# Expert up products as three one-pass products of tiles split in two parts

## The chip, the cores and the metric

The kernel runs on one core of a Trainium2 chip. The metric is the device time of one execution in microseconds (us). A core has a matrix engine (PE, with its weight loads listed apart as PEld), a vector engine (DVE), a scalar engine (ACT), GpSimd (POOL), a queue engine for transfers (SP), and 16 DMA engines that move data between the memory and the on-chip SBUF.

## The reference

A trunk of two layers over 512 tokens of width 1024, in float32. Each layer runs four mixers side by side (a state-space scan, a gated linear recurrence, a delta-rule recurrence and a sparse attention) and then an expert layer of product keys. What matters here is the expert layer: for each token and each of 8 heads, 16 of 16384 experts are chosen by the 16 best sums of two key scores; every chosen expert e gives `gate * gelu(u_e . x) * v_e`, and these are summed over the 128 picks of a token. `x` is the normalised hidden state, `u` and `v` are rows of 1024 numbers of two tables.

## The kernel before

The expert layer (`peer`) of one layer has three stages: `norm_and_transpose` (the normalised tokens, turned so that the width lies on the partitions, as a rounded part `x_hi` and a rest `x_lo`; beside them the last 256 tokens in full float32, `peer_x_late`), `query_and_rank` (the queries as three products hi*hi, lo*hi, hi*lo, then the scores and their ranking on DVE) and `experts`.

`experts` treats the tokens in two ways. Of the first two blocks of 128 tokens (SPARSE) the chosen rows are gathered: a step is one pick of 128 tokens, 256 steps in all; POOL gathers 128 rows of u and v (L1917) into one of 7 row slots, DVE takes the dot product with x (`dot`, L2113), ACT the GELU, DVE adds the scaled row to the hidden state 4 steps later (`add_row`, L2130), and the slot is gathered anew. The first 48 steps are summed on PE instead, by diagonals that POOL makes (L1925). The last two blocks (DENSE, 256 tokens) go through all 16384 experts as 128 tiles of 128: an up product of a tile of `peer_ut` (`with_u`, L1975, 8 matmuls of 256 columns in full float32), GELU on ACT (L2051), a multiplication by the gates on DVE (`gate_tile`, L2150), and a down product (`with_v`, L1995, 4 matmuls of 512 columns). The gates come from one-hot products in 64 quads (L2105, L2058, L1964, L2067), go out to memory and come back in chunks of 8 tiles.

The order is written out by hand in beats. Each engine goes through the same beats at its own pace, and semaphores alone tie them. Beats 0 to 81 choose the picks of three blocks (`choose_chunk`, in pieces on DVE) and spread the quads; meanwhile 18 up products are made ahead (`RUN_AHEAD`). From beat 82 (`TILES_AT`) there is one down product and one up product in each beat, and 204 of the 256 steps are spread over these 128 beats, 1.594 in each. DVE has the last block's choosing in beats 82 to 93. An up tile lies in one of 4 quarters of `k.xT` and is loaded by SP as soon as the product four tiles before is done; the down tiles have a ring of 4. SP, ACT, DVE and POOL each work strictly in the order written.

Of the kernel before, what the change touches and what calls it, by code (L numbers as in the profile page):

```python
# [123 lines left out]
def norm_and_transpose(nc, k, gain, hi, lo, weights, layer_tile, beside, late=None):  # L124


    ON_DVE = (2, 4, 6)
    with stage(nc, "weights_in", "beside_in", "zeroed", "squares", "dve_squares", "variance", "deviation", "inverse", "scaled", "turned",
               "hi_done", "late_act", "late_dve", "lo_done") as (block, s):
# [9 lines left out]
        if late is None:  # L139
            @block.gpsimd  # L140
            def _(pool):
                nc.gpsimd.memset(k.cols[:, :, 0:LEAD], 0.0).then_inc(s["zeroed"], 1)

        @block.scalar
        def _(act):
# [8 lines left out]
            for b in range(DB):  # L154
                act.wait_ge(s["turned"], b + 1)
                nc.scalar.activation(hi[:, b, :], k.bank[b][:, :], ACT.Copy, scale=k.vec[:, gain + b:gain + b + 1]).then_inc(s["hi_done"], 1)
                if late is not None and b not in ON_DVE:
                    nc.scalar.activation(late[:, b, :], k.bank[b][:, SEQ - late.shape[2]:], ACT.Copy,
                                         scale=k.vec[:, gain + b:gain + b + 1]).then_inc(s["late_act"], 1)

        @block.vector
        def _(dve):
# [12 lines left out]
            for b in range(DB):  # L175
                dve.wait_ge(s["hi_done"], b + 1)
                if late is not None and b not in ON_DVE:
                    dve.wait_ge(s["late_act"], b + 1 - len([c for c in ON_DVE if c < b]))
                nc.vector.scalar_tensor_tensor(out=lo[:, b, :], in0=k.bank[b][:, :], scalar=k.vec[:, gain + b:gain + b + 1],
                                               in1=hi[:, b, :].bitcast(F32), op0=ALU.mult, op1=ALU.subtract).then_inc(s["lo_done"], 1)  # L180
                if late is not None and b in ON_DVE:
                    nc.vector.tensor_scalar(late[:, b, :], k.bank[b][:, SEQ - late.shape[2]:], k.vec[:, gain + b:gain + b + 1], None,
                                            ALU.mult).then_inc(s["late_dve"], 1)
# [1478 lines left out]
def query_and_rank(nc, k, p, A, l, x_hi, x_lo, w_hi, w_lo):  # L1662

    tiles = 2 * HEADS
    with stage(nc, "tile_done", "q_out", "scores", "ranked", "dve_done", "hi_done", "lo_done", "gain_in", "x_ready",
# [12 lines left out]
        def _(act):  # L1678
# [6 lines left out]
            for n in range(tiles):  # L1685
# [5 lines left out]
                nc.scalar.copy(p.q[:, n % 2, :], k.bank[n % 4][:, :]).then_inc(s["q_out"], 1)  # L1691

# [144 lines left out]
def experts(nc, k, p, A, l):  # L1837
# [3 lines left out]
    with stage(nc, "dve_done", "shifted", "exps", "indexed", "chosen", "turned", "kept", "hot1", "hot2", "hot1_act", "spread", "copied",  # L1841
               "stored0", "stored1", "stored2", "stored3", "u_done", "gelus_u", "gated", "v_done", "dots", "gelus", "early_gelus", "early_coefs", "diagonals", "coefs", "summed", "early_in", "late_in", "y_added",
               "g_in0", "g_in1", *[f"u_in{n}" for n in range(U_RING)], *[f"v_in{n}" for n in range(V_RING)]) as (block, s):
# [4 lines left out]
        u_raw = k.xT[:, :, :].rearrange("p b t -> p (b t)").rearrange("p (n c) -> p n c", n=U_RING)  # L1848
# [26 lines left out]
        def _(sp):  # L1875
            def load_u(j):
                if j >= U_RING:
                    sp.wait_ge(s["u_done"], j - U_RING + 1)
                sp.dma_start(u_raw[:, j % U_RING, :], A["peer_ut"][bass.ds(l * TILES + j, 1), :, :]
                             .rearrange("a p c -> (a p) c")).then_inc(u_in[j % U_RING], 16)  # L1880
# [13 lines left out]
            for j in range(RUN_AHEAD + U_RING - 1):  # L1894
# [15 lines left out]
        def _(pool):  # L1910
# [37 lines left out]
        def _(pe):  # L1948
# [77 lines left out]
        def _(act):  # L2026
# [34 lines left out]
            def copy_quad(q):  # L2061
# [275 lines left out]
```

## Time and profile before

| | us |
|---|---|
| median of 3 runs (3700.8 to 3709.95) | 3701.93 |
| profiled execution, its own time | 3708.06 |
| its span, first to last instruction | 3706.4 |
| PE busy in the span | 3231.5 |
| DVE busy | 2383.5 |
| POOL busy | 905.5 |
| ACT busy | 807.4 |

Most of the time passes in the two expert layers; in the first layer `experts` lasts from 678 to 1840 us. Line numbers (L1975) are those of the program before. A group of rows gives how often an instruction ran, its mean duration, and what ended the idle time of its engine before it. GB/s is what all 16 DMA engines moved.

### The profile page before, as it was taken

How to read it: one execution, taken by the hardware profiler on the slowest of the kernel's cores; microseconds unless marked ns; L12 is line 12 of the kernel's file. 1: busy time of each engine (PE TensorE's matmuls, PEld its weight loads, DVE VectorE, ACT ScalarE, POOL GpSimd, SP SyncE). 2: the span in 40 equal slices, each digit the busy share in tenths (PEclk: the TensorE clock that was granted, in tenths of full speed). 3: DMA queues.
4: the chain of work that ended last, by engine and by line, in shares of the span. 5: the costliest groups of instructions: out<-in, count | busy, mean ns of one | idle time of the engine just before them, and what ended most of it. 6: DMA issues, size and time to landing. Idle time of an engine off the chain costs nothing. (4 is left out here: it accounts for less than half of the span.)

```text
span 3706.4 us, 40405 instructions
## 1 busy us (share of the span) xinstructions
PE 3231.5 (87%) x13500; PEld 2267.4 (61%) x13500; DVE 2383.5 (64%) x5198; ACT 807.4 (22%) x2020; POOL 905.5 (24%) x868
## 2 busy tenths in 40 slices
PE   7959879598799999999788589795987999999996
PEld 6737667465466666666266467584654666666652
DVE  4665346987776666666646553469886766666665
ACT  2433322156200000000033333221561000000000
POOL 0012203246322222222200231031462222222222
PEclk9969679799899999999989796897998999999998
DMA  3100112379999999999731010124799999999996
GB/s 118 46 1 2 72 57 75 142 242 374 358 417 416 417 417 414 416 416 402 288 104 38 1 43 31 60 71 153 258 395 350 417 417 416 417 414 414 415 401 276
DMA packets 235344, 943.34 MB, mean 255 GB/s; under 512 B 19584, under 2 KB 85632, under 8 KB 164864
## 3 DMA queue, kind: packets, MB, share of 16 engines
q0 software_dynamic: 73728, 536.90, 35.6%
q1 hardware_dynamic: 95360, 370.31, 26.4%
q10 hardware_dynamic: 66048, 33.56, 3.0%
q8 instruction: 106, 1.74, 0.2%
q14 instruction: 102, 0.84, 0.1%
HBM read 904.52 MB, written 35.65 MB: 254 GB/s over the span
## 5 line engine op out<-in xcount | busy, mean ns | idle before, releaser
L1975 PE MATMUL bank<-peer_x_late,xT 128*128 128x256 f32 x4096 | 941.3, 384 | 95.3 <-ACT peer_acts_u L2051 49.2
L1975 PEld LDWEIGHTS bank<-peer_x_late,xT 128*128 128x128 f32 x4096 | 789.0, 193 | 306.5 <-issue 151.8
L2113 DVE CUSTOM_DVE_ANT_0 peer_slots<-peer_slots,wide 128x1024 f32<-128x1024 f32 x512 | 628.5, 1228 | 527.3 <-DMA peer_slots<-in_peer_uv,peer_rows 525.8
L1917 POOL DMA_INDIRECT peer_slots<-in_peer_uv,peer_rows x512 | 538.1, 1051 | 1445.0 <-DVE h L2130 1307.2
L1995 PE MATMUL bank<-ring,peer_acts_u 128*128 128x512 f32 x1280 | 581.3, 599 | 58.4 <-DVE peer_acts_u L2150 41.3
L2130 DVE SCALAR_TENSOR_TENSOR h<-peer_slots,peer_coef,h 128x1024 f32<-128x1024 f32 x404 | 518.3, 1283 | 8.2 <-DVE peer_coef L2121 1.1
L1995 PEld LDWEIGHTS bank<-ring,peer_acts_u 128*128 128x128 f32 x1280 | 244.7, 192 | 312.6 <-issue 302.8
L1995 PE MATMUL bank<-ring,wide 128*128 128x512 f32 x768 | 347.1, 597 | 6.5 <-DMA ring<-in_peer_uv 6.5
L1995 PEld LDWEIGHTS bank<-ring,wide 128*128 128x128 f32 x768 | 146.8, 192 | 159.7 <-issue 146.2
L2051 ACT ACTIVATE peer_acts_u<-bank 128x256 f32<-128x256 f32 x160 | 60.2, 380 | 624.1 <-PE bank L1975 623.9
L2105 DVE TENSOR_TENSOR peer_hot<-iota,peer_picks 128x512 f32<-128x512 f32 x256 | 167.5, 700 | 44.2 <-PE bank L1964 33.2
L1964 PEld LDWEIGHTS bank<-peer_hot 128*128 128x128 f32 x1024 | 133.0, 198 | 100.2 <-ACT peer_hot L2058 83.2
L2041 ACT ACTIVATE peer_coef<-peer_dots 128x2 f32<-128x2 f32 x208 | 41.1, 199 | 691.1 <-DVE peer_dots L2113 673.0
L1982 PE MATMUL bank<-peer_slots,peer_diagonal 128*128 128x512 f32 x384 | 187.9, 616 | 0.0
L1964 PE MATMUL bank<-peer_hot 128*128 128x128 f32 x1024 | 143.7, 287 | 45.7 <-ACT peer_hot L2058 45.5
L1925 POOL TENSOR_SCALAR peer_diagonal<-ident,peer_coef 128x128 f32<-128x128 f32 x96 | 130.9, 1365 | 208.4 <-DVE peer_coef L2135 204.5
L2058 ACT ACTIVATE peer_hot<-peer_hot,peer_picks 128x128 f32<-128x128 f32 x512 | 163.1, 390 | 28.9 <-DVE peer_hot L2105 25.7
L197 PE MATMUL bank<-mix_x_hi,w_hi 128*128 128x512 f32 x384 | 154.0, 401 | 11.7 <-DVE w_lo L287 11.7
L1697 POOL TENSOR_TENSOR peer_w_lo<-ring,peer_w_hi 128x1024 fp32r<-128x1024 f32 x32 | 76.4, 2392 | 351.2 <-ACT peer_w_hi L1682 351.2
L198 PE MATMUL bank<-mix_x_lo,w_hi 128*128 128x512 f32 x384 | 152.8, 398 | 0.0
L199 PE MATMUL bank<-mix_x_hi,w_lo 128*128 128x512 f32 x384 | 152.7, 398 | 0.0
L287 DVE TENSOR_TENSOR w_lo<-ring,w_hi 128x1024 fp32r<-128x1024 f32 x48 | 58.6, 1225 | 114.9 <-ACT w_hi L267 114.7
(464 smaller groups left out, 4207.1 us busy)
## 6 DMA issues: line engine op xcount, KB each, us to landing
xT<-in_peer_ut SPq DMA_DIRECT2D x256, 512.0 KB, 15.4
ring<-in_peer_uv SPq DMA_DIRECT2D x256, 512.0 KB, 15.3
peer_staging<-gates SPq DMA_DIRECT2D x32, 1024.0 KB, 16.1
ring<-in_w_in SPq DMA_DIRECT2D x48, 512.0 KB, 3.6
ring<-in_peer_wq SPq DMA_DIRECT2D x32, 512.0 KB, 3.6
gates<-ring ACTq DMA_DIRECT2D x16, 1024.0 KB, 19.0
gates<-peer_staging ACTq DMA_DIRECT2D x16, 1024.0 KB, 18.6
nsa_w<-in_cmp_w SPq DMA_DIRECT2D x2, 4096.0 KB, 12.2
```

What stands on the lines that cost most here:

```text
L197: nc.tensor.matmul(out, left[0], right[0], start=first, stop=False)
L198: nc.tensor.matmul(out, left[0], right[1], start=False, stop=False)
L199: return nc.tensor.matmul(out, left[1], right[0], start=False, stop=last)
L1917: nc.gpsimd.indirect_dma_start(out=p.slots[:, n % ROW_SLOTS, :], out_offset=None, in_=A["peer_uv"], in_offset=bass.IndirectOffsetOnAxis(ap ...
L1964: last = nc.tensor.matmul(k.bank[2 + q % 2][:, :].rearrange("p (j t) -> p t j", t=4)[:, n, :], p.hot2[:, at, :], p.hot1[:, at, :], start=T ...
L1975: last = nc.tensor.matmul(k.bank[bank_of[j]][:, 0:DENSE], u_raw[:, j % U_RING, b * P:(b + 1) * P], p.x_late[:, b, :], start=b == 0, stop=b ...
L1982: last = nc.tensor.matmul(k.bank[5 + half][:, :], p.diagonal[:, m % DIAGONALS, :], p.slots[:, m % ROW_SLOTS, DM + half * 512:DM + (half + ...
L1995: last = nc.tensor.matmul(k.bank[4 + 2 * t + half][:, :], act_of(j)[:, t * P:(t + 1) * P], k.ring[:, j % V_RING, half * 512:(half + 1) * 5 ...
L2058: last = nc.scalar.activation(hot, hot, ACT.Copy, scale=p.picks[:, 2, 4 * q + n:4 * q + n + 1])
L2105: nc.vector.tensor_tensor(hot[:, at:at + 4, :], k.iota128[:, :].unsqueeze(1).to_broadcast([P, 4, P]), p.picks[:, n, 4 * q:4 * q + 4].unsqu ...
L2113: nc.vector.tensor_tensor_reduce(out=u, in0=u, in1=k.wide[:, t, :], scale=1.0, scalar=0.0, op0=ALU.mult, op1=ALU.add, accum_out=p.dots[:, ...
L2130: nc.vector.scalar_tensor_tensor(out=k.h[:, t, :], in0=p.slots[:, m % ROW_SLOTS, DM:2 * DM], scalar=p.coef[:, t, pick:pick + 1], in1=k.h[: ...
```

## The change

An up tile is no longer multiplied in full float32. ACT copies it to a rounded part (`high`), POOL subtracts that from the tile (`low`), and PE makes three products of the parts, 24 matmuls instead of 8, in a type that goes through the array in one pass; the third product is left out for lo*lo. ACT and POOL do this one beat ahead of PE. There is a ring of three raw tiles, two rounded parts and a single rest, so that `low` of a tile waits for the product before. SP reloads a raw tile after `low`, not after the product. The full-precision copy of the late tokens goes; ACT copies the two parts of x during the query stage instead. To make room, 6 row slots instead of 7, rows added 3 steps later instead of 4, 14 tiles ahead instead of 18, 16 activations kept instead of 20; `xT` and two small tensors are held for the mixers only, and `index_f` shares the memory of `rest`.

```diff
-ROW_SLOTS = 7
-LAG = 4
+ROW_SLOTS = 6
+LAG = 3
-ACTS = 20
-OWN_ACTS = 12
-RUN_AHEAD = 18
-U_RING = 4
+ACTS = 16
+OWN_ACTS = 8
+RUN_AHEAD = 14
+U_RING = 3
# norm_and_transpose: the copies to `late` on ACT (L158) and DVE (L182) go
# query_and_rank, ACT, after the copy of q:
+                if 2 <= n < 10:
+                    kept, x = (p.x_hi, x_hi) if n < 6 else (p.x_lo, x_lo)
+                    at = slice((n - 2) % 4 * 2, (n - 2) % 4 * 2 + 2)
+                    nc.scalar.copy(kept[:, at, :], x[:, at, SEQ - DENSE:].bitcast(F32)).then_inc(s["x_kept"], 1)
# experts, SP:
                 if j >= U_RING:
-                    sp.wait_ge(s["u_done"], j - U_RING + 1)
+                    sp.wait_ge(s["u_low"], j - U_RING + 1)
-            for j in range(RUN_AHEAD + U_RING - 1):
+            for j in range(RUN_AHEAD + U_RING):
                 load_u(j)
# experts, POOL:
+            def low(j):
+                pool.wait_ge(s["u_high"], j + 1)
+                if j:
+                    pool.wait_ge(s["u_done"], j)
+                nc.gpsimd.tensor_tensor(p.u_lo[:, :], p.u_raw[:, j % U_RING, :], p.u_hi[:, j % 2, :].bitcast(F32),
+                                        ALU.subtract).then_inc(s["u_low"], 1)
+            low(0)
             for n in range(ROW_SLOTS):
                 gather(n)
             for beat in range(BEATS):
+                for j in now(u_until, beat + 1):
+                    low(j)
                 for n in now(steps_until, beat):
# experts, PE, with_u:
-                pe.wait_ge(u_in[j % U_RING], 16 * (j // U_RING + 1))
+                pe.wait_ge(s["u_high"], j + 1)
...
-                for b in range(DB):
-                    last = nc.tensor.matmul(k.bank[bank_of[j]][:, 0:DENSE], u_raw[:, j % U_RING, b * P:(b + 1) * P], p.x_late[:, b, :],
-                                            start=b == 0, stop=b == DB - 1)
+                out = k.bank[bank_of[j]][:, 0:DENSE]
                 for b in range(DB):
+                    c = slice(b * P, (b + 1) * P)
+                    nc.tensor.matmul(out, p.u_hi[:, j % 2, c], p.x_hi[:, b, :], start=b == 0, stop=False)
+                    nc.tensor.matmul(out, p.u_hi[:, j % 2, c], p.x_lo[:, b, :], start=False, stop=False)
+                pe.wait_ge(s["u_low"], j + 1)
+                for b in range(DB):
+                    last = nc.tensor.matmul(out, p.u_lo[:, b * P:(b + 1) * P], p.x_hi[:, b, :], start=False, stop=b == DB - 1)
# experts, ACT:
+            def high(j):
+                act.wait_ge(u_in[j % U_RING], 16 * (j // U_RING + 1))
+                if j >= 2:
+                    act.wait_ge(s["u_done"], j - 1)
+                nc.scalar.copy(p.u_hi[:, j % 2, :], p.u_raw[:, j % U_RING, :]).then_inc(s["u_high"], 1)
+            high(0)
             exps(0)
             for beat in range(BEATS):
+                for j in now(u_until, beat + 1):
+                    high(j)
```

## Rows read from the trace of the kernel before

**Rows 1.** The page's 40 slices: DMA share in tenths, GB/s; a DMA queue (packets, MB).

```profile
DMA  3100112379999999999731010124799999999996
GB/s 118 46 1 2 72 57 75 142 242 374 358 417 416 417 417 414 416 416 402 288 104 38 1 43 31 60 71 153 258 395 350 417 417 416 417 414 414 415 401 276
q0 software_dynamic: 73728, 536.90, 35.6%
```

**Rows 2.** Windows of layer 0: span, busy us of PE, PEld, DVE, ACT, POOL, PEclk, DMA, GB/s.

```profile
700.00:760.00 60.00, 39.27 (x168) 33.45 (x169) 53.53 (x177) 9.34 (x23) 11.81 (x10) 0.78 0.57 202
...
980.00:1020.00 40.00, 40.00 (x137) 26.03 (x137) 38.60 (x102) 5.17 (x12) 11.30 (x8) 0.98 0.84 310
1020.00:1700.00 680.00, 671.91 (x2324) 443.00 (x2323) 445.45 (x671) 45.88 (x177) 159.48 (x160) 0.99 1.02 416
```

**Rows 3.** Groups by form, 1200 to 1600 us: busy, mean ns, idle before.

```profile
L1975 PE MATMUL bank<-peer_x_late,xT 128*128 128x256 f32 x899 | 207.2, 384 | 8.0 <-DMA xT<-in_peer_ut 7.9
...
L2113 DVE CUSTOM_DVE_ANT_0 peer_slots<-peer_slots,wide 128x1024 f32<-128x1024 f32 x94 | 115.4, 1227 | 117.9 <-DMA peer_slots<-in_peer_uv,peer_rows 117.9
```

**Rows 4.** Timeline of the tile beats from 1402 us: start, us, instruction.

```profile
1402.29 1.23 DVE L2113 CUSTOM_DVE_ANT_0 peer_slots<-peer_slots,wide 128x1024 f32<-128x1024 f32 x1 [0.64 <-DMA peer_slots<-in_peer_uv,peer_rows]
1402.89 3.62 PE L1975 MATMUL bank<-peer_x_late,xT 128*128 128x256 f32 x16
...
1403.44 1.28 DVE L2130 SCALAR_TENSOR_TENSOR h<-peer_slots,peer_coef,h 128x1024 f32<-128x1024 f32 x1
1404.64 0.42 DVE L2150 TENSOR_TENSOR peer_acts_u<-peer_acts_u,peer_staging 128x256 f32<-128x256 f32 x1
...
1406.34 3.60 PE L1995 MATMUL bank<-ring,peer_acts_u 128*128 128x512 f32 x8
...
1409.78 3.62 PE L1975 MATMUL bank<-peer_x_late,xT 128*128 128x256 f32 x16
```

**Rows 5.** Timeline of PE in the query stage.

```profile
585.16 0.39 PE L197 MATMUL bank<-ffn_x_hi,peer_w_hi 128*128 128x512 f32 x1
...
589.24 0.39 PE L197 MATMUL bank<-ffn_x_hi,peer_w_hi 128*128 128x512 f32 x1
...
589.92 1.05 PE L1711 MATMUL bank<-peer_keys,peer_q 128*128 128x128 f32 x8
```

**Rows 6.** The splitting of weights in the query stage, each line: ns min/median/max.

```profile
L1682 ACT CAST peer_w_hi<-ring x32: 1041/1047/1049, 560.3 to 2500.2; 128x1024 fp32r<-128x1024 f32 x32
L1697 POOL TENSOR_TENSOR peer_w_lo<-ring,peer_w_hi x32: 2345/2395/2402, 561.5 to 2501.3; 128x1024 fp32r<-128x1024 f32 x32
```

**Rows 7.** Timeline of POOL and DVE in the delta-rule mixer, and line L1019.

```profile
2111.57 1.20 POOL L1117 TENSOR_TENSOR rw_beta_c<-rw_betT,same 128x256 f32<-128x256 f32 x2
...
2112.32 0.42 DVE L1017 TENSOR_TENSOR rw_m<-bank,rw_masks 128x256 f32<-128x256 f32 x1
2112.73 1.38 POOL L1117 TENSOR_TENSOR rw_v_c<-rw_vT,same 128x256 f32<-128x256 f32 x2
2112.77 0.86 DVE L1019 TENSOR_TENSOR rw_m<-rw_m,ident 128x256 f32<-128x256 f32 x1
...
L1019 DVE TENSOR_TENSOR rw_m<-rw_m,ident x16: 424/436/859, 267.7 to 2190.9; 128x256 f32<-128x256 f32 x16
```

**Rows 8.** The diagonals on POOL, beside dots (L1925) and at the end (L1942).

```profile
L1925 POOL TENSOR_SCALAR peer_diagonal<-ident,peer_coef x96: 602/1507/2430, 735.8 to 2787.4; 128x128 f32<-128x128 f32 x96
...
L1942 POOL TENSOR_SCALAR peer_diagonal<-ident,peer_coef x12: 592/602/603, 1829.1 to 3679.7; 128x128 f32<-128x128 f32 x12
```

**Rows 9.** Waits of 700 to 760 us: us in total, times, longest.

```profile
PE bank L1975 <- ACT peer_acts_u L2051: 24.6, 1, 24.6
...
DVE peer_hot L2105 <- ACT peer_picks L2034: 5.0, 1, 5.0
```

**Rows 10.** Timeline of `norm_and_transpose` before the experts.

```profile
550.16 6.16 PE L190 MATMUL bank<-ident,wide 128*128 128x128 f32 x32 [11.61 <-DVE wide L173]
...
558.62 0.74 DVE L179 SCALAR_TENSOR_TENSOR ffn_x_lo<-bank,vec,ffn_x_hi 128x512 fp32r<-128x512 f32 x1
```

More of the change, by code:

```diff
@@ L121, in _, with norm_and_transpose @@
             step(nc.gpsimd.memset(k.first_row[:, :], 0.0))
-def norm_and_transpose(nc, k, gain, hi, lo, weights, layer_tile, beside, late=None):
-    ON_DVE = (2, 4, 6)
+def norm_and_transpose(nc, k, gain, hi, lo, weights, layer_tile, beside, clear=True):
     with stage(nc, "weights_in", "beside_in", "zeroed", "squares", "dve_squares", "variance", "deviation", "inverse", "scaled", "turned",
-               "hi_done", "late_act", "late_dve", "lo_done") as (block, s):
+               "hi_done", "lo_done") as (block, s):
         @block.sync
@@ L137, in _ @@
             sp.wait_ge(s["beside_in"], 16 * len(beside))
-        if late is None:
+        if clear:
             @block.gpsimd
@@ L156, in _ @@
                 nc.scalar.activation(hi[:, b, :], k.bank[b][:, :], ACT.Copy, scale=k.vec[:, gain + b:gain + b + 1]).then_inc(s["hi_done"], 1)
-                if late is not None and b not in ON_DVE:
-                    nc.scalar.activation(late[:, b, :], k.bank[b][:, SEQ - late.shape[2]:], ACT.Copy,
-                                         scale=k.vec[:, gain + b:gain + b + 1]).then_inc(s["late_act"], 1)
         @block.vector
@@ L1664, in query_and_rank @@
     tiles = 2 * HEADS
-    with stage(nc, "tile_done", "q_out", "scores", "ranked", "dve_done", "hi_done", "lo_done", "gain_in", "x_ready",
+    with stage(nc, "tile_done", "q_out", "scores", "ranked", "dve_done", "hi_done", "lo_done", "x_kept", "gain_in", "x_ready",
                *[f"weights_in{u}" for u in range(SLOTS)]) as (block, s):
@@ L1842, in experts @@
                "stored0", "stored1", "stored2", "stored3", "u_done", "gelus_u", "gated", "v_done", "dots", "gelus", "early_gelus", "early_coefs", "diagonals", "coefs", "summed", "early_in", "late_in", "y_added",
-               "g_in0", "g_in1", *[f"u_in{n}" for n in range(U_RING)], *[f"v_in{n}" for n in range(V_RING)]) as (block, s):
+               "u_high", "u_low", "g_in0", "g_in1", *[f"u_in{n}" for n in range(U_RING)], *[f"v_in{n}" for n in range(V_RING)]) as (block, s):
         row_in = k.row_in
@@ L2209, in peer @@
             norm_and_transpose(nc, k, VEC["ffn_norm"], x_hi, x_lo, A["peer_wq"], l * 16,
[L2210 removed]
+                               [(p.keys[:, :], A["peer_keys"][bass.ds(l, 1), :, :].rearrange("a p c -> (a p) c"))], False)
             query_and_rank(nc, k, p, A, l, x_hi, x_lo, w_hi, w_lo)
[L2212 removed]
+        p.index_f = p.rest[:, 2:4, :].rearrange("p a (h k) -> p (a h) k", k=TOP)
         p.sums = sb("peer_sums", [P, HEADS, TOP, TOP])
@@ L2230, in peer, with final_norm @@
         p.acts_u = sb("peer_acts_u", [P, OWN_ACTS * DENSE])
+        p.u_raw = sb("peer_u_raw", [P, U_RING, DM])
+        p.u_hi, p.u_lo = sb("peer_u_hi", [P, 2, DM], F32R), sb("peer_u_lo", [P, DM], F32R)
         p.slots = sb("peer_slots", [P, ROW_SLOTS, 2 * DM])
         experts(nc, k, p, A, l)
-def final_norm(nc, k, A, out):
+def final_norm(nc, k, A, out, gain, squares):
     with stage(nc, "gain_in", "squares", "variance", "deviation", "dve_done", "normed", "stored") as (block, s):
@@ L2238, in _ @@
         def _(sp):
-            sp.dma_start(k.xT[:, 0:2, :].rearrange("p a c -> p (a c)"), A["final_norm"].to_broadcast([P, DM])).then_inc(s["gain_in"], 16)
+            sp.dma_start(gain[:, :], A["final_norm"].to_broadcast([P, DM])).then_inc(s["gain_in"], 16)
             for t in range(TT):
@@ L2249, in _ @@
                     act.wait_ge(s["squares"], t)
-                nc.scalar.activation(k.xT[:, 2:4, :].rearrange("p a c -> p (a c)"), k.h[:, t, :], ACT.Square,
+                nc.scalar.activation(squares[:, :], k.h[:, t, :], ACT.Square,
                                      accum_out=k.stat[:, t:t + 1]).then_inc(s["squares"], 1)
@@ L2264, in _ @@
                 nc.vector.scalar_tensor_tensor(out=k.wide[:, t, :], in0=k.h[:, t, :], scalar=k.stat[:, 12 + t:13 + t],
-                                               in1=k.xT[:, 0:2, :].rearrange("p a c -> p (a c)"),
-                                               op0=ALU.mult, op1=ALU.mult).then_inc(s["normed"], 1)
+                                               in1=gain[:, :], op0=ALU.mult, op1=ALU.mult).then_inc(s["normed"], 1)
 def program(nc, A, out):
@@ L2302, in program @@
             with ExitStack() as held:
+                k.xT = held.enter_context(nc.sbuf_tensor("xT", [P, DB, SEQ], F32))
+                k.lru_w = held.enter_context(nc.sbuf_tensor("lru_w", [P, 2, 2, 64], F32))
+                k.lora = held.enter_context(nc.sbuf_tensor("lora", [P, 512], F32))
                 k.cols = held.enter_context(nc.sbuf_tensor("cols", [P, N_COLS, LEAD + SEQ], F32))
@@ L2322, in program @@
             peer(nc, k, A, l, gates)
-        final_norm(nc, k, A, out)
+        with ExitStack() as last:
+            final_norm(nc, k, A, out, last.enter_context(nc.sbuf_tensor("final_gain", [P, DM], F32)),
+                       last.enter_context(nc.sbuf_tensor("final_squares", [P, DM], F32)))
 def kernel(**inputs):
```

20 lines of the change are left out of this document (5 added, 15 removed).

## The prediction

> **What bounds the kernel now.** I read the page's slices first. In the nine or ten slices of each layer that belong to the tile beats the transfers run at 414 to 417 GB/s [rows 1], and no slice is above that. The windows say the same of 1020 to 1700 us, with PE busy 672 of 680 us and DVE 445 [rows 2]. Two limits lie on each other there. PE: the up product is 16 records in 3.45 us, the down product 8 in 3.45, and a beat is 1409.78 - 1402.89 = 6.89 us [rows 4]. DMA: a beat moves an up tile and a down tile of 0.524 MB each, an eighth of a gate chunk of 1.049 MB, and 1.594 gathers of 536.90 / 512 = 1.049 MB [rows 1], in sum 2.85 MB, which takes 6.85 us at 416 GB/s. So PE is the bound by a hair, and now and then it waits for an up tile [rows 3]: whatever is taken off PE, the beat can fall by 0.04 us and no further. DVE shows the reserve of the other engines: it waits 118 us for rows in 94 steps [rows 3], 1.25 us each or 2.0 in a beat.
>
> Outside the tile beats I looked for a place where PE or DVE is the limit. From 700 to 760 us DVE is busy 53.5 of 60 us with choosing while transfers run at 202 GB/s [rows 2]; PE stood 24.6 us because its banks were full, then made up the tiles ahead, and DVE waited once, 5.0 us, for picks that PE had turned late [rows 9]. From 980 to 1020 us DVE is busy 38.6 of 40 and the transfers fall to 310 GB/s [rows 2]: there DVE is the bound, since it has the last block's choosing in the first twelve tile beats.
>
> **The change part by part,** for one layer, then doubled.
>
> *Norm and query stage.* The last rest of x on DVE ends at 559.36 us, and the turning on PE at 556.32 [rows 10]. Without the eight copies ACT and DVE follow PE by one copy and one subtraction, so some 1.5 us go. The copies that ACT makes instead lie in its waits for PE in the query stage, where a tile takes PE 24 x 0.227 = 5.4 us [rows 5] and ACT 1.05 for the split [rows 6] and one copy more; I cost them at nothing.
>
> *PE.* The step of a one-pass matmul of 512 columns is (589.24 - 585.16) / 18 = 0.227 us, for 18 lie between these two [rows 5], 0.013 over its 512 columns at 2.4 GHz. The trace has none of 256 columns in one pass. With the same addition it is 0.12 us; the nearest small ones, records of 128 columns in two passes, take 1.05 / 8 = 0.13 [rows 5]. So 24 take 2.9 to 3.1 us, against 3.45; I take 2.9. At the other end the step stays at 0.227, as if 256 columns saved nothing, and the product takes 5.4. PE's beat becomes 6.35 us, below the transfers' 6.85: no gain beyond 0.04 x 102 = 4 us.
>
> *ACT.* `high` is a copy like L1682, 1.05 us [rows 6] in a beat in which ACT now works 45.9 / 680 of the time [rows 2]. Behind it wait the GELUs that DVE needs; a tile that lands late would hold them, but a beat of lead covers that. Nothing.
>
> *POOL.* `low` is the operation of L1697, 2.39 us [rows 6]. POOL has 159.5 / 680 x 6.89 = 1.6 us of gather issues in a beat [rows 2], so by its own time it fits. What it does to DVE decides. In the mixer a POOL product started at 2112.73 us and 0.04 us later a DVE product whose operands both lie in SBUF; it took 0.859 us where the same takes 0.424 alone, while L1017, with one operand in a bank, ran under POOL in its usual 0.42; and the pair of POOL products that began there took 1.38 us instead of 1.20 [rows 7]. So one stops the other, and POOL's 0.62 us product stopped DVE until 0.48 after its own start, all but 0.14. The other direction shows in the diagonals: 0.60 us alone, 1.5 in the middle beside DVE's dots and hots [rows 8]. In the tile beats DVE's three large operations all read two operands from SBUF: dot (slots, wide), row sum (slots, h), gate (activations, staging). From start to start they take 1.15 and 1.20 us, and 0.42 [rows 4]: 1.594 x 2.35 + 0.42 = 4.17 us in a beat, 4.3 with the small coefficient products. `low` adds 2.39 - 0.14 = 2.25 in which DVE stands: 6.55 of 6.85 us.
>
> The Trainium skill has a rule against this, in SBUF — State Buffer, Who interferes with whom: a DVE instruction with two SBUF inputs and a GpSimd instruction that reads SBUF exclude each other, and the later one blocks for the whole instruction. The trace agrees with the blocking (435 ns). By the rule a `low` would cost DVE 2.39 rather than 2.25, another 16 us in 114 beats.
>
> DVE is then the second full resource. At the lower end its standing falls into its 2.0 us of waits for rows, and the beat stays 6.85. At the upper end the waits stay and the beat is 8.55. The waits come from full transfers and shrink as soon as the beat grows, so I am near the lower end. What stays late is a gather that has queued behind `low` on POOL: it meets one with a chance of 2.39 / 6.85 = 35%, for 1.2 us on average, 1.594 x 0.35 x 1.2 = 0.67 us in a beat. Three gathers are in flight after the change as before (7 - 4, 6 - 3), which hides part; I take a third or so, 0.25 us. The 14 last beats have no up product and stay as they are. The first twelve are bound by DVE already: 12 x 2.25 = 27 us of standing, between nothing and all; choosing also has operations with one operand, which run under `low`, so I take half, 14. The 102 others: 102 x 0.25 = 25.5.
>
> *The tiles ahead.* 13 `low`s come after the first gathers, 29 us of lock, into 60 us in which DVE is 53.5 busy. PE's part falls from 18 x 3.45 to 14 x 2.9 us, but `low` has a single rest, so a tile cannot follow faster than 2.39 + 8 x 0.12 = 3.35 us and the chain is hardly shorter. Half of the 29 meets operations with two operands, 14.5; DVE's idle 6.5 and the 5.0 it waited for PE can go: +3 (from -5, all hidden, to +22).
>
> *Slots and lag.* During the quads a gather now needs the row sum of its own step on PE (4 records, 1.8 us by [rows 4]) and not of the step before. In full for 40 steps that is 72 us, nothing if rows still come in time. The transfers fill that stretch (slices of 358 to 374 GB/s, [rows 1]), so an issue a little later only shortens the queue: +1.
>
> *Tiles loaded before the tile beats.* 17 instead of 21: 2.1 MB move into the full stretch, 5 us at 416 GB/s, but only where DMA is the bound; in my case DVE is, and I count 0.
>
> Sum for a layer: -1.5 + 3 + 1 + 14 + 25.5 = 42 us; for two 84. The profiled execution took 3708.06, 6 above the median of 3701.93; from the median, 3786.
>
> **The rivals.**
>
> *DMA stays the bound, not slower.* The standing of DVE falls into its waits for rows and costs nothing. For it: 2.0 us of waits in a beat against 2.25. Against it: the fit is tight and the first twelve beats have no such waits. Then -1.5 - 5 for the wait on PE, +5 for the four tiles, -4 for 6.89 to 6.85: -5.5 in a layer, 3691, and 3675 to 3712 around it. It decides when the dots' waits for rows shrink by what the `low`s take and the tile beats still move 415 GB/s.
>
> *POOL's order makes a convoy.* `low` stands between the gathers of two beats, and each gather waits for a row sum that DVE cannot make during `low`. If DVE is never ahead, a beat is 2.39 + 1.594 x 2.35 + 1.0 for the last issue + 0.6 to get in = 7.75 us: 0.88 x 114 = 100 in a layer, 3900 with nothing else and 3935 with half of the first stretches' cost. Against it: rows land up to three steps ahead, so DVE can be ahead.
>
> *The products get no cheaper.* At 0.227 us a matmul, the product takes 5.4 us and the beat 8.9: 2.0 x 114 in a layer, 4160. Only the lack of a row at 256 columns speaks for it.
>
> **How the numbers follow.** Forecast (DVE held by `low`) 60%, DMA stays the bound 25%, convoy 12%, no cheaper 3%. A measurement of this kernel tells 0.3%, 11 us, from no change. Of the second case 9 in 25 lie below 3691, the rest within 11 us; all others are slower: faster 0.09, same 0.16, slower 0.75. My own case by its bounds: 3730 to 3860. The range reaches down to the second case's middle and up to a mild convoy: 3692 to 3880.
>
> **What would show it.** Dots, row sums and gates with means well above 1.23, 1.28 and 0.42 us, single ones up to 2.3 longer; `low` above 2.39 where DVE came first; tile beats of 7.1 us and below 410 GB/s, with PE waiting for `u_low`; the up product's step near 0.12 us. Wrong, if the tile beats stay at 416 GB/s and DVE's durations as they are (the first rival), or if a beat is 7.7 us and POOL is the engine that everything waits for (the second).

## The result, and the profile after

The changed kernel takes 3886.64 us (median of 4 runs, 3882.35 to 3891.9) where the kernel before, run beside it, takes 3703.42 (4 runs, 3700.8 to 3709.95): a ratio of 1.0492, 95% interval 1.0478 to 1.0507, or 183 us more. The forecast was 84 us more and its range ended at 3880: the direction came true, the size did not, and the time lies outside the range.

The page's first lines of the changed kernel, to be read against [rows 1]: busy time by engine, then GB/s in 40 slices.

```profile
PE 3183.1 (82%) x15548; PEld 2264.6 (58%) x15548; DVE 2838.1 (73%) x5192; ACT 1050.7 (27%) x2282; POOL 1597.9 (41%) x1124
...
GB/s 114 43 1 48 23 76 49 142 264 357 334 378 393 382 396 393 394 387 387 300 103 33 1 48 30 79 61 147 285 366 332 378 391 391 396 387 388 390 390 271
```

The slices of the tile beats move 378 to 396 GB/s where they moved 414 to 417. The same windows as [rows 2], busy us of PE, PEld, DVE, ACT and POOL, then PEclk, DMA and GB/s (980 to 1020 us is an earlier stage here: the first gate product starts at 1006.30 us, before at 977.34):

```profile
700.00:760.00 60.00, 25.63 (x158) 24.03 (x159) 57.20 (x171) 13.93 (x21) 26.76 (x14) 0.70 0.45 167
980.00:1020.00 40.00, 23.13 (x84) 12.93 (x83) 29.16 (x63) 4.83 (x9) 16.23 (x13) 0.79 0.86 334
...
1020.00:1700.00 680.00, 615.89 (x2972) 416.89 (x2971) 595.45 (x657) 130.48 (x260) 410.22 (x241) 0.96 0.99 386
```

DVE went from 445 to 595 us of 680, POOL from 159 to 410, and PE, which had 8 us without work, has 64. The groups of 1200 to 1600 us by form, against [rows 3]:

```profile
L2129 DVE CUSTOM_DVE_ANT_0 peer_slots<-peer_slots,wide 128x1024 f32<-128x1024 f32 x88 | 175.3, 1992 | 54.7 <-DMA peer_slots<-in_peer_uv,peer_rows 54.2
L1925 POOL TENSOR_TENSOR peer_u_lo<-peer_u_raw,peer_u_hi 128x1024 fp32r<-128x1024 f32 x55 | 136.2, 2475 | 1.5 <-PE bank L1984 0.3
L2146 DVE SCALAR_TENSOR_TENSOR h<-peer_slots,peer_coef,h 128x1024 f32<-128x1024 f32 x88 | 131.6, 1495 | 1.6
```

A dot takes 1.99 us where it took 1.23, a row sum 1.50 where it took 1.28; 88 steps fit where 94 did. What DVE waited for rows in 1020 to 1700 us, before and after (us in total, times, longest):

```profile
DVE peer_slots L2113 <- DMA peer_slots<-in_peer_uv,peer_rows: 200.3, 144, 4.7
```

```profile
DVE peer_slots L2129 <- DMA peer_slots<-in_peer_uv,peer_rows: 80.5, 66, 4.0
```

Line by line it looks as forecast (timeline of the tile beats; brackets hold the wait ahead of an instruction):

```profile
1404.08 3.63 DVE L2129 CUSTOM_DVE_ANT_0 peer_slots<-peer_slots,wide 128x1024 f32<-128x1024 f32 x1 [0.75 <-DMA peer_slots<-in_peer_uv,peer_rows]
...
1404.22 2.39 POOL L1925 TENSOR_TENSOR peer_u_lo<-peer_u_raw,peer_u_hi 128x1024 fp32r<-128x1024 f32 x1
...
1404.38 0.28 PE L1981 MATMUL bank<-peer_x_lo,peer_u_hi 128*128 128x256 f32 x1
...
1404.49 0.28 PE L1980 MATMUL bank<-peer_x_hi,peer_u_hi 128*128 128x256 f32 x1
...
1404.61 0.28 PE L1981 MATMUL bank<-peer_x_lo,peer_u_hi 128*128 128x256 f32 x1
...
1406.67 1.21 PE L1984 MATMUL bank<-peer_x_hi,peer_u_lo 128*128 128x256 f32 x8 [0.60 <-POOL peer_u_lo L1925]
...
1412.92 2.56 POOL L1925 TENSOR_TENSOR peer_u_lo<-peer_u_raw,peer_u_hi 128x1024 fp32r<-128x1024 f32 x1
...
1413.20 3.36 DVE L2146 SCALAR_TENSOR_TENSOR h<-peer_slots,peer_coef,h 128x1024 f32<-128x1024 f32 x1
```

The dot of 1404.08 and the row sum of 1413.20 end about a microsecond after the POOL subtraction beside them: they stand while it runs. Below, the **lock** is short for this standing of DVE beside a POOL subtraction, and a **hold** is the time that it adds. PE's step is 0.117 us (median of the starts in 1200 to 1600 us, at a granted clock of 1.0 around these rows: 1404.38, 1404.49, 1404.61).

To see where the 183 us went I took five stretches of a layer from the timelines: from the first dot to the first one-hot product (the **tiles ahead** run here), to the first gate product (**quads**), to the gate product of tile 14 (**first beats**), to that of tile 113 (**middle**), and to the layer's end (**tail**). The table gives the two layers added, as difference in us from the profiled run of before, whose own stretches are 76.8, 437.9, 176.3, 1338.0 and 220.8. Each row is one profiled execution; middle and tail trade some 10 to 20 us with each other, so they are read as a sum.

| kernel | ahead | quads | first beats | middle | tail |
|---|---|---|---|---|---|
| **after** | 40.5 | 15.2 | 30.1 | 108.5 | -14.5 |
| e1 write only | 42.7 | 12.6 | 6.0 | 26.3 | -12.2 |
| e2 GELU first | 16.0 | 20.2 | 25.2 | 119.7 | -8.7 |
| e3 sizes alone | 0.1 | 15.6 | -0.2 | 13.1 | -2.6 |
| e4 lone subtraction | 29.1 | 8.7 | 26.4 | 130.9 | -10.4 |
| e5 lone memsets | 0.6 | 8.0 | 6.1 | 6.9 | -1.6 |
| e13 e4 with seven slots | 31.7 | -8.0 | 22.3 | 3.9 | -15.4 |
| e14 two halves | 24.5 | 9.3 | 25.7 | 136.8 | -5.5 |
| e16 lag 2 in tile beats | 41.7 | 24.4 | 25.3 | 24.7 | -31.4 |
| e17 e16 with GELU first | 15.9 | 15.8 | 25.6 | 25.6 | -30.6 |

Three lines of the changed kernel's timeline, layer 0: the first one-hot product, which ends the tiles ahead, with its wait for the picks; and the gate products of tiles 14 and 113, between which the middle lies:

```profile
778.22 1.17 DVE L2121 TENSOR_TENSOR peer_hot<-iota,peer_picks 128x512 f32<-128x512 f32 x1 [19.54 <-ACT peer_picks L2042]
...
1108.86 0.42 DVE L2166 TENSOR_TENSOR wide<-wide,peer_staging 128x256 f32<-128x256 f32 x1
...
1831.85 0.42 DVE L2166 TENSOR_TENSOR peer_acts_u<-peer_acts_u,peer_staging 128x256 f32<-128x256 f32 x1
```

The middle is (1831.85 - 1108.86) / 99 = 7.30 us a beat. Before, the same products start at 1065.59 and 1734.46 us, 6.76 a beat.

### The profile page after: what moved, and what is told of

Read it like the earlier page. It is cut to its first block and busy times, and to the rows that moved or that the text cites. A ratio compares the mean times of both kernels' runs of the same rounds, so it can differ in the third digit from the quotient of the medians.

```text
span 3880.6 us, 45513 instructions
## 1 busy us (share of the span) xinstructions
PE 3183.1 (82%) x15548; PEld 2264.6 (58%) x15548; DVE 2838.1 (73%) x5192; ACT 1050.7 (27%) x2282; POOL 1597.9 (41%) x1124
## 3 DMA queue, kind: packets, MB, share of 16 engines
q1 hardware_dynamic: 95360, 370.31, 25.7%
## 5 line engine op out<-in xcount | busy, mean ns | idle before, releaser
L2129 DVE CUSTOM_DVE_ANT_0 peer_slots<-peer_slots,wide 128x1024 f32<-128x1024 f32 x512 | 899.6, 1757 | 342.4 <-DMA peer_slots<-in_peer_uv,peer_rows 339.1
L1925 POOL TENSOR_TENSOR peer_u_lo<-peer_u_raw,peer_u_hi 128x1024 fp32r<-128x1024 f32 x256 | 644.3, 2517 | 150.1 <-PE bank L1984 98.6
L1980 PE MATMUL bank<-peer_x_hi,peer_u_hi 128*128 128x256 f32 x2048 | 598.1, 329 | 94.0 <-ACT peer_u_hi L2085 53.9
L1981 PE MATMUL bank<-peer_x_lo,peer_u_hi 128*128 128x256 f32 x2048 | 509.7, 286 | 0.0
L2003 PE MATMUL bank<-ring,wide 128*128 128x512 f32 x1024 | 483.9, 618 | 18.1 <-DVE wide L2166 18.1
L1980 PEld LDWEIGHTS bank<-peer_x_hi,peer_u_hi 128*128 128x128 f32 x2048 | 396.6, 194 | 165.7 <-ACT peer_u_hi L2085 100.9
L1984 PE MATMUL bank<-peer_x_hi,peer_u_lo 128*128 128x256 f32 x2048 | 315.1, 299 | 193.6 <-POOL peer_u_lo L1925 193.3
L1981 PEld LDWEIGHTS bank<-peer_x_lo,peer_u_hi 128*128 128x128 f32 x2048 | 397.7, 194 | 49.8 <-issue 49.8
L1984 PEld LDWEIGHTS bank<-peer_x_hi,peer_u_lo 128*128 128x128 f32 x2048 | 278.1, 201 | 213.9 <-POOL peer_u_lo L1925 213.4
L2085 ACT CAST peer_u_hi<-peer_u_raw 128x1024 fp32r<-128x1024 f32 x256 | 264.4, 1034 | 171.5 <-PE bank L1984 139.9
```

The costliest lines, as they stand in the source:

```text
L1925: nc.gpsimd.tensor_tensor(p.u_lo[:, :], p.u_raw[:, j % U_RING, :], p.u_hi[:, j % 2, :].bitcast(F32), ALU.subtract).then_inc(s["u_low"], 1)
L1980: nc.tensor.matmul(out, p.u_hi[:, j % 2, c], p.x_hi[:, b, :], start=b == 0, stop=False)
L1981: nc.tensor.matmul(out, p.u_hi[:, j % 2, c], p.x_lo[:, b, :], start=False, stop=False)
L1984: last = nc.tensor.matmul(out, p.u_lo[:, b * P:(b + 1) * P], p.x_hi[:, b, :], start=False, stop=b == DB - 1)
L2003: last = nc.tensor.matmul(k.bank[4 + 2 * t + half][:, :], act_of(j)[:, t * P:(t + 1) * P], k.ring[:, j % V_RING, half * 512:(half + 1) * 5 ...
L2085: nc.scalar.copy(p.u_hi[:, j % 2, :], p.u_raw[:, j % U_RING, :]).then_inc(s["u_high"], 1)
```

## The experiments

Each ratio below is to the kernel before, run beside it; its median was 3701 to 3707 us in all of them.

### Is it the lock, and what else is there?

**e1, a subtraction that reads nothing.** The change with `low`'s subtraction replaced by three memsets of `u_lo`, somewhat longer on POOL (0.957 us each). The rest of the split is zero, so the third product adds nothing.

```
-  tensor_tensor(u_lo, u_raw, u_hi, subtract)
+  memset(u_lo) x3
```

> In place of the subtraction of low, POOL writes zeros three times over the same tile (so the product with the rest adds nothing): as long or longer on POOL (three times 0.95 us and two waits), in the same place of its order and with the same waits before and behind it, but it reads nothing from SBUF. Theory 1, DVE stands while POOL reads: the dots and row sums go back to 1.23 and 1.28 us, the tile beats from 7.3 to about 6.85 us, and the time falls by some 130 us to about 3755. Theory 2, POOL's order and PE's wait for the rest make a convoy: the beats stay at 7.3 us or grow, 3885 to 3920. The tiles made ahead cost the same in both.

Measured 3783.03 us, 1.0224 (1.0187 to 1.0260): 104 us better than the change, where 130 were expected. First beats and middle come back (dots at 1.225 us, 412 GB/s), the tiles ahead do not: 42.7 us stay, so their loss is not the lock's.

**e2, the GELU first.** The change with ACT's `high` loop moved behind the loop of `gelu_u` in the beat.

```
-  for j in now(u_until, beat + 1): high(j)
   for j in now(u_until, beat - GELU_LAG): gelu_u(j)
+  for j in now(u_until, beat + 1): high(j)
```

> ACT makes the rounded part of the next tile after the GELUs of the beat, not before them. If the 20 us lost among the tiles made ahead come from ACT's order (a GELU that frees the bank stands behind a copy that waits for the product before, 4.64 us from tile to tile), the tiles come every 3.4 us and some 15 us a layer return: about 3857. If they come from DVE being stopped by the subtractions there, nothing changes: 3887.

Measured 3869.56 us, 1.0440 (1.0408 to 1.0472), 17 below the change where 30 were expected; the tiles ahead alone give back 24.5 in the table. Rows of the change show how their loss came about (timelines of ACT and of PE):

```profile
748.58 1.04 ACT L2085 CAST peer_u_hi<-peer_u_raw 128x1024 fp32r<-128x1024 f32 x1 [3.21 <-PE bank L1984]
749.53 0.38 ACT L2059 ACTIVATE peer_acts_u<-bank 128x256 f32<-128x256 f32 x1
753.21 1.04 ACT L2085 CAST peer_u_hi<-peer_u_raw 128x1024 fp32r<-128x1024 f32 x1 [3.31 <-PE bank L1984]
```

```profile
750.05 0.36 PE L1980 MATMUL bank<-peer_x_hi,peer_u_hi 128*128 128x256 f32 x1 [1.56 <-ACT peer_acts_u L2059]
```

The copy waits for an earlier product, and the GELU, whose bank the next product needs, stands behind it: 753.21 - 748.58 = 4.63 us a tile, where 3.35 was forecast. PE's turning of the picks stands behind these products, and DVE waits 19.5 us for the picks (row 778.22 above) where it waited 5.0 [rows 9]. With the GELU first, a tile still takes 3.8 to 4.6 us from `low` to `low` (735.0 to 759.3 us in e2), not the 3.4 expected; some of these `low`s take 2.95 and 3.10 us.

**e3, the sizes alone.** The kernel before with the six sizes of the change and its own products.

```
+ROW_SLOTS, LAG, ACTS, OWN_ACTS, RUN_AHEAD, U_RING = 6, 3, 16, 8, 14, 3
```

> The kernel before with the sizes alone: six row slots, rows added three steps later, 14 tiles ahead, 16 activations, three up tiles in the ring; the up products stay in full float32 and POOL subtracts nothing. If the sizes do little by themselves, as in the prediction: the quads 7 us longer and 5 us for the tiles not loaded ahead, in each layer, about 3725. If the shorter lag and the smaller rings are what makes the tile beats longer: 7.1 to 7.3 us a beat and 3780 or more.

Measured 3729.74 us, 1.0063 (1.0044 to 1.0082): 28 us where about 24 were expected, over half in the quads.

**e4, a subtraction for which nobody waits.** e3 with one POOL subtraction of two halves of `x_late` into an unused row, for each up tile, where `low` would stand.

```
+  for j in now(u_until, beat + 1): gpsimd.tensor_tensor(spare, x_late[:, 0:4], x_late[:, 4:8], subtract)
```

> The sizes alone, with one idle subtraction of the same form and size on POOL for each up tile, at the place of low in POOL's order, between two constant halves of the late tokens into a spare tile. Nobody waits for it and it waits for nobody but itself. Theory 1, the two engines exclude each other: dots and row sums are stopped by up to 2.2 us, and the time rises above the sizes alone by 60 to 130 us, mostly in the tile beats. Theory 2, the chain through the rest is what costs: within 20 us of the sizes alone.

Measured 3894.27 us, 1.0518 (1.0482 to 1.0553): 165 us over e3, and as slow as the change with none of its products. The expectation was too low. Its groups by form, 1200 to 1600 us:

```profile
L2119 DVE CUSTOM_DVE_ANT_0 peer_slots<-peer_slots,wide 128x1024 f32<-128x1024 f32 x86 | 188.4, 2191 | 53.9 <-DMA peer_slots<-in_peer_uv,peer_rows 53.8
...
L1935 POOL TENSOR_TENSOR peer_spare<-peer_x_late 128x1024 f32<-128x1024 f32 x54 | 129.9, 2406 | 1.1
```

**e5, memsets in its place.** The control: e4 with three memsets of the unused row, 2.87 us of POOL a beat in the same place, reading nothing.

```
-  tensor_tensor(spare, ...)
+  memset(spare) x3
```

> The changed sizes (3730 us) plus, for each up tile, three memsets of an unused row on POOL in the place of the lone subtraction: about the same POOL time per tile in the same place of POOL's order, but nothing is read. If the subtraction costs by holding the memory access that VectorE's dots and sums need, this is 3715 to 3750 us, with dots at 1.2 to 1.3 us each. If it costs by POOL's own time and order (gathers and diagonals issued later), it is near the lone subtraction: 3850 to 3900 us, with dots at 1.2 us but longer waits for rows.

Measured 3728.88 us, 1.0074 (1.0057 to 1.0091), e3's time. So POOL's time and order cost nothing by themselves; what costs is that POOL reads:

```profile
L1936 POOL MEMSET peer_spare<- 128x1024 f32 x176 | 168.3, 957 | 6.8
...
L2122 DVE CUSTOM_DVE_ANT_0 peer_slots<-peer_slots,wide 128x1024 f32<-128x1024 f32 x94 | 115.1, 1225 | 117.1 <-DMA peer_slots<-in_peer_uv,peer_rows 117.1
```

**e6, the rest on VectorE.** e2 with `low` moved from POOL's block to DVE's, behind the gate products; it computes the whole function.

```
-  pool: low(j)
+  dve:  low(j)
```

> The change with the subtraction moved from POOL to VectorE, behind the beat's own dots, and the GELU ahead of the rounded copy on ScalarE; it computes the whole function. If the lock between POOL and VectorE is what made the tile beats long, dots fall back to 1.2 to 1.3 us, VectorE gains one subtraction of about 1.1 us per beat beside 4.5 us, and the beat is 6.7 to 7.0 us: 3740 to 3790 us in all. If the beats are long because the tiles' data go through three engines whatever these are, VectorE's order becomes the convoy and the time stays at 3850 to 3920 us.

Measured 3786.37 us, 1.0227 (1.0210 to 1.0244). Dots are back at 1.221 us and `low` takes 1.253 on DVE: 100 us better than the change and 83 better than e2, whose order it has.

**e7, e1 and e2 in one** (the rest is zero again).

> The write-only run and the GELU-first run in one (the rest of the split is zero, so the third product adds nothing): if the two causes are independent, the gains of 104 and 17 us add: 3766 us, 3750 to 3780. If the tiles ahead were slow because POOL's work stands late and not because of the GELU's place, GELU first gives nothing here: 3783 us.

Measured 3768.07 us, 1.0177 (1.0157 to 1.0196), as if the two gains add. Against e1 the 15 us are hardly clear of the noise (the intervals touch), but the tiles ahead, the stretch in which the GELU's place tells, go from 42.7 to 22.9 us over the kernel before.

### How much of a hold is too much?

**e9 and e10, less of a hold.** e4 with a product of one tile and a constant, and with the subtraction over half of the columns.

```
e9   +  tensor_scalar(spare, x_late[:, 0:4], 2.0, mult)
e10  +  tensor_tensor(spare[:, 0:512], x_late..[:, 0:512], x_late..[:, 0:512], subtract)
```

> The lone subtraction's kernel with a product of one tile and a constant in the subtraction's place: POOL reads one tile of 128x1024 where it read two, writes the same. If what costs is any reading by POOL, this is 3800 to 3900 us and dots are near 2 us. If it takes an operation with two tile operands to hold VectorE off, it is 3725 to 3750 us, as with memsets, and dots stay at 1.2 to 1.3 us.

> The lone subtraction over half of the columns (128x512 and 128x512 in, 128x512 out). If each subtraction holds VectorE off for as long as it lasts, half the length costs about half of the 165 us: 3790 to 3830 us. If the price is one per subtraction, whatever its length, it stays at 3870 to 3900 us; if the slack of the row's wait swallows a short one, it is under 3770 us.

Measured 3735.27 us, 1.0078 (1.0061 to 1.0096), and 3745.86, 1.0115 (1.0099 to 1.0131): 6 (within the noise) and 16 over e3. Neither rival for e9 was right in full: the dots do get longer, but hardly cost. e10 is not half of e4's 165 us but a tenth: a hold of this size is nearly free here. In both, dots take 1.61 us (e10, groups by form):

```profile
L2119 DVE CUSTOM_DVE_ANT_0 peer_slots<-peer_slots,wide 128x1024 f32<-128x1024 f32 x93 | 149.8, 1611 | 103.2 <-DMA peer_slots<-in_peer_uv,peer_rows 102.6
...
L1935 POOL TENSOR_TENSOR peer_spare<-peer_x_late 128x512 f32<-128x512 f32 x59 | 76.5, 1296 | 1.3
```

**e14, two halves.** e4's subtraction as two of 512 columns, one at the head of POOL's beat, one behind its gathers.

```
+  head: tensor_tensor(spare[:, 0:512], ...)    behind the gathers: tensor_tensor(spare[:, 512:1024], ...)
```

> The lone subtraction cut in two halves of 512 columns, one at the head of POOL's beat as before and one behind the beat's gathers: as much held time in all, in pieces of 1.3 us. One half alone cost 16 us over the sizes. If the length of one hold decides, this costs twice that, 3755 to 3785 us. If the held time in sum decides, it stays near the whole subtraction: 3850 to 3900 us.

Measured 3895.08 us, 1.0512 (1.0479 to 1.0546), e4's time: the held time in sum counts, not the length of one piece.

**e13, one gather more in flight.** e4 with seven slots at a lag of 3.

```
-ROW_SLOTS, LAG = 6, 3
+ROW_SLOTS, LAG = 7, 3
```

> The lone full subtraction (3894 us) with seven row slots at a lag of 3: four gathers in flight where there were three. If the waits for rows that stay, about 0.9 us in a beat, come of gathers that are issued too late behind the subtraction, one more in flight takes most of them: 0.4 to 0.8 us in each of some 100 beats, 3740 to 3815 us. If VectorE's own time under the lock is the whole price, nothing moves: 3875 to 3900 us.

Measured 3740.11 us, 1.0088 (1.0070 to 1.0106): 154 of the 165 us are gone, with DVE still held (busy 6.12 us in a beat of the middle, where e4 has 6.45 and e3 4.47). Its window, and its waits on DVE in that window:

```profile
1020.00:1700.00 680.00, 664.47 (x2299) 437.56 (x2298) 613.73 (x666) 44.38 (x176) 476.69 (x258) 0.99 1.01 409
```

```profile
DVE peer_coef L2127 <- ACT peer_coef L2047: 56.4, 19, 6.4
DVE peer_slots L2119 <- DMA peer_slots<-in_peer_uv,peer_rows: 5.8, 7, 1.4
```

DVE is busier than in the change (614 against 595 us), yet a beat is 6.78 us. Waits for rows are 5.8 us where the change has 80.5 and the kernel before 200.3. The slot by itself gives nothing in these beats: without a subtraction, six slots (e8) have -5.6 us in middle and tail by the table's measure and seven (e15) -3.5, with one (e4, e13) 120.5 and -11.5.

**e16 and e17, the same in the change itself.** The lag is 3 up to the third tile beat and 2 from there, so that six slots hold four gathers in flight; e17 has e2's order on ACT too. Both compute the whole function.

```
+LAG, LATE_LAG = 3, 2
+def done_at(n): the row n - LAG up to the third tile beat, then n - LATE_LAG (both rows once, at the change)
-  gather(n - LAG + ROW_SLOTS) ... add_row(n - LAG)
+  for m in done_at(n): gather(m + ROW_SLOTS) ... add_row(m)
```

> The change with a lag of 2 instead of 3 from the third tile beat on: four gathers in flight with six slots, all else as it is. If the lock costs the tile beats time only because three gathers in flight do not cover it, the some 50 us per layer that beats 14 to 113 lost come back: 3775 to 3800 us, a beat of 6.8 to 6.9 us, waits for rows under 0.3 us per beat. If in the change the beat is set by the product that waits for the subtraction, it stays at 3860 to 3890 us.

> The same with the GELU ahead of the rounded copy on ScalarE. If the two causes are independent, the 17 us of the GELU's place add: 3757 to 3783 us. If VectorE at 90% in the tile beats eats them, it is as the run beside it.

Measured 3780.22 us, 1.0199 (1.0183 to 1.0216), and 3754.75, 1.0139 (1.0122 to 1.0156). e16 takes back 106 us, 101 of them in middle and tail by the table, with dots still held (groups by form):

```profile
L2136 DVE CUSTOM_DVE_ANT_0 peer_slots<-peer_slots,wide 128x1024 f32<-128x1024 f32 x92 | 151.2, 1643 | 34.1 <-DMA peer_slots<-in_peer_uv,peer_rows 33.6
L2153 DVE SCALAR_TENSOR_TENSOR h<-peer_slots,peer_coef,h 128x1024 f32<-128x1024 f32 x92 | 145.6, 1583 | 1.6
```

e17 gains 25 more, a little below its range. The expectation that waits would fall under 0.3 us a beat missed: 45.4 us in the 680 are 0.46.

### The slots

**e8, e11, e12, e15, e18: slots and lags in the kernel before.** No POOL subtraction is in any of them. e11 and e12 spend the released tile memory on an eighth slot (`u_raw` of three tiles of its own, `xT`, `lru_w` and `lora` released); e18 has e16's rule.

```
e8   +ROW_SLOTS, LAG = 6, 3
e11  +ROW_SLOTS, LAG, U_RING = 8, 4, 3
e12  +ROW_SLOTS, LAG, U_RING = 8, 5, 3
e15  +ROW_SLOTS, LAG = 7, 3
e18  +ROW_SLOTS, LAG, LATE_LAG = 7, 3, 2
```

> The kernel before with six row slots and a lag of 3 alone, ahead tiles and rings as they were. If the sizes' cost lies in the rows (fewer gathers in flight), all of the sizes run is here: 3722 to 3735 us, 9 to 10 us per layer in the quad beats. If it lies in the 14 tiles ahead, whose four fewer tiles run later, this is 3698 to 3710 us.

> The kernel before, its up products and 18 tiles ahead as they were, with the change's release of the mixers' tile memory spent on an eighth row slot (u tiles in a ring of three of their own). One slot and one lag less cost 17 us. If what that took away is gathers in flight while the quads are made, an eighth slot gives some of it back: 3688 to 3700 us. If seven slots already keep the queue full, nothing changes: 3700 to 3710 us.

> The same with a lag of 5, so that as many gathers are in flight as in the kernel before and each row's later use may come one step later. If the lag is what six slots with a lag of 3 lost, this gains as much or more than the eighth slot alone: 3685 to 3698 us. If the number of gathers in flight is, it is 3700 to 3710 us.

> The kernel before with a lag of 3 alone, seven slots kept: four gathers in flight where before had three. Six slots with a lag of 3 cost 17 us. If that is the price of the shorter lag (a gather waits for the row sum of its own step), it stays here or is partly paid back by the fourth gather: 3708 to 3722 us. If it is the price of the slot, this is 3695 to 3707 us.

> The kernel before with a lag of 3 up to the tile beats and 2 in them: five gathers in flight with seven slots, where a lag of 3 alone gave four. The tile beats of before move 414 to 417 GB/s, so if the transfers bound them more gathers give nothing: 3693 to 3705 us, as with a lag of 3. If waits for ScalarE's coefficients come to bind at the shorter lag, it is slower: 3705 to 3730 us.

| run | median us | ratio, 95% interval |
|---|---|---|
| e8 | 3720.28 | 1.0043 (1.0028 to 1.0058) |
| e11 | 3711.08 | 1.0028 (1.0013 to 1.0042) |
| e12 | 3714.76 | 1.0030 (1.0017 to 1.0042) |
| e15 | 3698.20 | 0.9978 (0.9963 to 0.9994) |
| e18 | 3690.74 | 0.9963 (0.9949 to 0.9977) |

e8, e11, e12 and e18 lie 1 to 5 us outside the nearest of their ranges. e8 is 17 of e3's 28 us, and its quads have 27.4 in the table's terms. e15 keeps the shorter lag but has the slot back, and with it a fourth gather in flight, and loses nothing: the seventh slot pays for the shorter lag. Which of the two cost the 17 us is not told apart, since e8 has three gathers in flight like the kernel before. The quads bear it out over many runs: all fourteen profiled runs with six slots and a lag of 3 there are 8 to 27 us longer, the three with seven slots and that lag -8 to 4. An eighth slot gains nothing; e11's quads are 16.2 us longer, in one profiled run, and why was not looked for. e18 is the fastest run of the study, 13 us under the kernel before. Its waits on DVE in 1020 to 1700 us, against the 200.3 above:

```profile
DVE peer_coef L2128 <- ACT peer_coef L2048: 215.6, 64, 15.5
DVE peer_slots L2120 <- DMA peer_slots<-in_peer_uv,peer_rows: 22.0, 20, 1.9
```

The waits for rows have gone over into waits for ACT's coefficients, while the transfers still move 414 GB/s.

## Why the prediction missed the size

**The step that failed** is the one on DVE in the tile beats: "At the lower end its standing falls into its 2.0 us of waits for rows ... The waits come from full transfers and shrink as soon as the beat grows, so I am near the lower end", with a remainder of 0.25 us a beat for gathers that queue behind `low`, of which "three gathers are in flight after the change as before, which hides part". The beat grew by 7.30 - 6.76 = 0.54 us; middle and tail of both layers grew by 94 us where 51 was forecast. Held time was even over-estimated: DVE's busy time grew by 1.96 us a beat (595.45 / 680 x 7.30 = 6.39 against 445.45 / 680 x 6.76 = 4.43), not by 2.25. What failed is what the waits could absorb: they fell only from 200.3 to 80.5 us in 680, that is from 2.0 to 0.86 us a beat.

The reason is that these waits were not free time. Right behind the dot of step n DVE makes the row sum of step n - 4 (n - 3 in the change), and its slot takes the gather of step n + 3 in both kernels (7 - 4, 6 - 3). So dot, row sum, gather and landing are a loop that lasts three steps. Its parts, from the starts, ends and landings in the traces (means in us over the loops of layer 0 between 1120 and 1700 us, 122 to 134 in each run):

| part of the loop | before | after | e3 | e10 | e4 |
|---|---|---|---|---|---|
| dot | 1.23 | 1.98 | 1.23 | 1.61 | 2.20 |
| from it to the row sum | 0.26 | 0.30 | 0.36 | 0.07 | 0.23 |
| row sum | 1.28 | 1.47 | 1.28 | 1.30 | 1.33 |
| from it to the gather on POOL | 0.30 | 0.41 | 0.29 | 0.32 | 0.42 |
| from the gather's start to its landing | 9.59 | 9.09 | 9.46 | 9.58 | 9.32 |
| from landing to the dot | 0.10 | 0.49 | 0.17 | 0.04 | 0.37 |
| three steps | 12.75 | 13.72 | 12.79 | 12.93 | 13.88 |

Before, a row is used 0.10 us after it lands: the loop is as long as its three steps, and a longer dot or row sum makes the steps longer. In the change these two are 0.94 us longer, the ways between the parts 0.54, and the landing, 0.50 sooner, is all that comes back. The 0.97 in three steps is 0.52 in a beat of 1.594 steps, close to the 0.54 measured; the second layer has 12.78 and 13.79. The term that the prediction kept, a gather that queues behind `low`, is the 0.11 ahead of the gather, the smaller part. e10's longer dot goes almost all into what lies open in e3, 0.36 ahead of the row sum and 0.17 ahead of the dot, 0.53 together; e4's dot is 0.97 longer, nearly twice that. With four gathers in flight rows lie ready before their dots, for 1.79 us in e13 and 0.73 in e16, and the loss is gone with the lock in place.

**Tiles ahead: +3 forecast, +20 a layer measured.** Here the term "Behind it wait the GELUs ... Nothing" on ACT was wrong: the rounded copy waits for a product and holds the GELU behind it. e2 takes 12 of the 20 back. The 8 that stay are not the lock's either: e7, which has neither, keeps 11. They may come of the single rest: a tile was forecast at 3.35 us and takes 3.8 to 4.6 in e2. No run gave the rest a second buffer, so that stays open. Half of the 29 us of lock, which the forecast took as 14.5, is what e4 shows (14.6 a layer), but it was not hidden by the 11.5 us set against it; in the change the two do not add, since e1, without the lock, has the same 21.

**Slots and lag: +1 forecast, 8 a layer in the quads.** e3 has 8 with the old products and e8 the 17 us in the whole kernel. "An issue a little later only shortens the queue" was wrong in that stretch.

**Right:** the first beats (14 a layer forecast, 15 measured; e1 and e5 are 6 us over the kernel before in both layers together, so most of it is the lock; that half of the 27 would count was a guess, and its closeness is luck); PE's step (0.12 forecast, 0.117); the norm stage (1.5 us forecast; the last rest of x ends 1.95 us after the turning instead of 3.04); `low` holding dots and row sums, and transfers below 410 GB/s with PE waiting for `u_low`. In sum 20 + 8 + 15 + 47 = 90 us a layer, against 42.

**The rivals.** That the standing falls into the waits is true of e10, whose hold is a third of `low`'s, and of e13, with a fourth gather; not of the change. The convoy through POOL's order was not it: memsets in the same order cost nothing (e5). But one link of it, that "each gather waits for a row sum that DVE cannot make during `low`", is the loop above, and the beat, 7.30 us, went half of the way from 6.85 to the 7.75 forecast for it. Products that get no cheaper: no.

What stays open: of e17's 51 us over the kernel before, the table puts 16 into the tiles ahead, 16 into the quads and 26 into the first beats, and no run tried to take the last away with `low` on POOL.

## What to carry to other kernels

An engine's waits are spare time only if nothing that ends them depends on the engine itself. Here each wait for a row closed a loop over the engine's own row sums, and of the 1.48 us that the lock put on that loop 0.50 came back; add up the loop's parts and count the gathers in flight before a hold is booked as hidden. And when an operation is put ahead of another in an engine's order, ask what the new one waits for, not only how long it takes: a copy of 1.04 us, on an engine with 9.34 of 60 us busy there [rows 2], cost 12 us a layer.

## What the runs showed of the hardware

- **A POOL operation with one tile operand holds DVE for a part of its length only.** In e9 the product takes 2.80 us, and a dot that starts 0.05 us behind it takes 2.10, 0.87 over its 1.23 (timeline); the 86 dots of that run that start within 0.2 us of such a product take 1.96 to 2.30:

```profile
1402.01 2.80 POOL L1935 TENSOR_SCALAR peer_spare<-peer_x_late 128x1024 f32<-128x1024 f32 x1
1402.06 2.10 DVE L2119 CUSTOM_DVE_ANT_0 peer_slots<-peer_slots,wide 128x1024 f32<-128x1024 f32 x1 [1.01 <-DMA peer_slots<-in_peer_uv,peer_rows]
```

The Trainium skill, SBUF — State Buffer, Who interferes with whom, has a DVE instruction with two SBUF inputs contend with a GpSimd instruction that reads SBUF and not with one that only writes it; e5's dots of 1.225 us beside memsets agree. Its section SBUF: two separate sides has the later of two contending instructions block for the whole of the other; the length agrees for the two-operand subtraction (a dot of 3.63 us beside one of 2.39), and the one-operand product above does not agree.

- **Even a 128x2 product stands.** The coefficient products, 0.158 us before, have a mean of 1.04 us in e13 and 0.74 in e16 (e13, groups by form):

```profile
L2127 DVE TENSOR_TENSOR peer_coef<-peer_coef,peer_gate 128x2 f32<-128x2 f32 x47 | 48.8, 1037 | 41.8 <-ACT peer_coef L2047 41.8
```

- **A dot that is recorded as started first can still be the one held:** it starts at 1404.08, the subtraction at 1404.22, and the dot takes 3.63 us. So the recorded starts do not tell which of two will stand.
- **One-pass products of 256 columns step at 0.117 us,** half of the 0.227 of 512 columns [rows 5], both at a granted clock of 1.0.
